# The MLP's up-projection as seven products of quarter blocks, with its outputs kept in DRAM

## The diff under test

The 4096 x 1024 up-projection runs as 8 groups of four feature blocks. In each, the weights (two feature halves, two halves of k) and the activations (two halves of k, two halves of the tokens) are 2 x 2 blocks, and seven products of such blocks (Strassen's algorithm in Winograd's form) replace eight. There are 14 products of 128 output features to a group, each 4 blocks of k x 3 x 2 matmuls of 264 columns. Sums of weight blocks are made on VectorE, and products that several outputs share are copied from PSUM and added there. Four sums of activations are made once, before and during the first group. The results, squared, go to a DRAM scratch tensor by half blocks of 128 x 528; once all of the up-projection is done, the down-projection (32 blocks as before) reads them back through three buffers and splits them on ScalarE, VectorE and GpSimd. The diff, cut to its core:

```diff
+HT, QT = T // 2, T // 4
+NUP = DFF // (4 * P)
...
+        u_d = dram("u_scratch", [DFF // P, P, T])
...
+        X_B11, X_T1, X_B21, X_B22 = (tuple(x[:, n] for x in (xgH, xgL)) for n in range(4))
+        X_T2, X_T3, X_T4 = (tuple(x[:, n] for x in (xtH, xtL)) for n in range(3))
+        B_R, B_P, B_Q1, B_Q0 = (banks[:, 2 * n:2 * n + 2, 0:QT] for n in range(4))
+        raw_a = (Wraw[:, 1], room[:, 0:D].rearrange("p (k n) -> p k n", n=P))
+        raw_b = (Wraw[:, 0], room[:, 1088:1088 + D].rearrange("p (k n) -> p k n", n=P))
+        K1, K2 = slice(0, 4), slice(4, 8)
+        s_a, s_b = ([up_s[:, 2 * i + x].rearrange("p (k n) -> p k n", n=P) for i in range(2)] for x in range(2))
+        fill_c = fill[:].rearrange("p s t -> p (s t)")[:, 0:HT]
+        cblk = [up_c[:, n] for n in range(4)] + [fill_c]
+        t_g, t_2, t_4 = tx[:], fill_c, cblk[3]
+        u_in = (tx[:], room[:, 0:HT], room[:, HT:T])
+        ugH, ugL = (x[:].rearrange("p s k c -> p (s k c)").rearrange("p (k t) -> p k t", t=T) for x in (xgH, xgL))
+
...
+        def ring(x, g):
+
+            r = (g + 2) % 4
+            return x[:, r // 2, 4 * (r % 2):4 * (r % 2) + 4]
+
...
+            def u_load(k):
+                q, half, m = k // 16, k // 8 % 2, k % 8
+                if k % 16 == 0:
+                    for x, per in enumerate((3, 1, 2, 1, 1)):
+                        sp.wait_ge(sem(f"u_out{x}"), upto(f"u_out{x}", 16 * per * (2 * q + 2)))
+                if k >= 3:
+                    x = "dve" if k % 2 else "pool"
+                    sp.wait_ge(sem(f"u_low_{x}"), upto(f"u_low_{x}", (k - 3) // 2 + 1))
+                sp.dma_start(u_in[k % 3], u_d[8 * q + m, :, HT * half:HT * half + HT]).then_inc(sem(f"u_loaded{k % 3}"), 16)
+
...
+            def up_low(d, p, src):
+                g = 14 * d + p
+                pool.wait_ge(sem("up_hi"), upto("up_hi", g + 1))
+                G.tensor_tensor(ring(WL, g), src, ring(WH, g).bitcast(F32), ALU.subtract).then_inc(sem("up_lo"), 1)
+
+            def xt_low(kt):
+                pool.wait_ge(sem("xt_hi"), upto("xt_hi", 3 * kt + 1))
+                G.tensor_tensor(X_T3[1][:, kt], t_g, X_T3[0][:, kt].bitcast(F32), ALU.subtract).then_inc(sem("xt_lo_pool"), 1)
+                pool.wait_ge(sem("xt_hi"), upto("xt_hi", 3 * kt + 3))
+                G.tensor_tensor(X_T4[1][:, kt], t_4, X_T4[0][:, kt].bitcast(F32), ALU.subtract).then_inc(sem("xt_lo_pool"), 1)
+
...
+            def up_high(d, p, src):
+                g = 14 * d + p
+                if g < 4:
+                    act.wait_ge(sem("d_done"), 3 * (N_MLP + g // 2))
+                else:
+                    act.wait_ge(sem("up_done"), upto("up_done", g - 3))
+                A.activation(ring(WH, g), src, ACT.Copy).then_inc(sem("up_hi"), 1)
+
+            def up_copy(d, p, bank, block):
+                act.wait_ge(sem("up_done"), upto("up_done", 14 * d + p + 1))
+                A.activation(in_banks(block), bank, ACT.Copy).then_inc(sem("up_copied"), 1)
+
+            def up_out(d, nth, x, n, half):
+                act.wait_ge(sem("up_scaled"), upto("up_scaled", 8 * d + nth + 1))
+                A.activation(cblk[x], cblk[x], ACT.Square).then_inc(sem("up_squared"), 1)
+                act.wait_ge(sem("up_squared"), upto("up_squared", 8 * d + nth + 1))
+                act.dma_start(u_d[n, :, HT * half:HT * half + HT], cblk[x]).then_inc(sem(f"u_out{x}"), 16)
+
+            def xt_g(kt):
+                if kt:
+                    act.wait_ge(sem("xt_lo_pool"), upto("xt_lo_pool", 2 * kt - 1))
+                A.activation(t_g, x1[:, kt, HT:T], ACT.Copy, scale=vec[:, NORM2 + kt:NORM2 + kt + 1]).then_inc(sem("xt_g"), 1)
+
+            def xt_high(kt):
+                for x, src in enumerate((t_g, t_2, t_4)):
+                    act.wait_ge(sem("xt_f"), upto("xt_f", 3 * kt + x + 1))
+                    A.activation((X_T3, X_T2, X_T4)[x][0][:, kt], src, ACT.Copy).then_inc(sem("xt_hi"), 1)
+
+            def u_high(k):
+                q = k // 16
+                act.wait_ge(sem(f"u_loaded{k % 3}"), upto(f"u_loaded{k % 3}", 16 * (k // 3 + 1)))
+                if k == 0:
+                    act.wait_ge(sem("up_done"), upto("up_done", 14 * NUP - 6))
+                elif k == 16:
+                    act.wait_ge(sem("up_done"), upto("up_done", 14 * NUP))
+                    act.wait_ge(sem("up_lo"), upto("up_lo", 14 * NUP))
+                    for x, per in enumerate((3, 1, 2, 1, 1)):
+                        act.wait_ge(sem(f"u_out{x}"), upto(f"u_out{x}", 16 * per * NUP))
+                elif k % 16 == 0:
+                    done(act, N_MLP + 8 * q - 9, 2)
+                A.activation(u_cols(u_of(q)[0], k), u_in[k % 3], ACT.Copy).then_inc(sem("u_high"), 1)
...
+                up_copy(d, 4, B_Q1, cblk[0])
+                up_high(d, 8, s_b[0])
+                kept_rows(*kept_at(3 * d + 1))
+
+                if d:
+                    act.wait_ge(sem("u_out3"), upto("u_out3", 16 * d))
+                else:
+                    act.wait_ge(sem("xt_lo_pool"), upto("xt_lo_pool", 8))
+                up_copy(d, 5, B_R, cblk[3])
...
+            def up_sum1(d, i):
+                dve.wait_ge(sem(f"raw_b{i}"), upto(f"raw_b{i}", 16 * (d + 1)))
+                if d:
+                    dve.wait_ge(sem("up_lo"), upto("up_lo", 14 * d - 10 + 4 * i))
+                else:
+                    done(dve, N_MLP - 1, 2)
+                V.tensor_tensor(s_a[i], raw_b[i][:, K1], raw_b[i][:, K2], ALU.add).then_inc(sem("s_made"), 1)
+
+            def up_sum2(d, i):
+                dve.wait_ge(sem(f"raw_a{i}"), upto(f"raw_a{i}", 16 * (d + 1)))
+                if d:
+                    dve.wait_ge(sem("up_lo"), upto("up_lo", 14 * d - 5 + i))
+                dve.wait_ge(sem("s_made"), upto("s_made", 8 * d + 4 * i + 1))
+                V.tensor_tensor(s_b[i], s_a[i], raw_a[i][:, K1], ALU.subtract).then_inc(sem("s_made"), 1)
+
+            def up_sum3(d, i):
+                V.tensor_tensor(raw_b[i][:, K1], raw_a[i][:, K1], raw_b[i][:, K1], ALU.subtract).then_inc(sem("s_made"), 1)
+
+            def up_sum4(d, i):
+                dve.wait_ge(sem("s_made"), upto("s_made", 8 * d + 4 * i + 2))
+                dve.wait_ge(sem("up_lo"), upto("up_lo", 14 * d + 2 + 4 * i))
+                V.tensor_tensor(s_a[i], raw_a[i][:, K2], s_b[i], ALU.subtract).then_inc(sem("s_made"), 1)
+
...
+            def up_add(d, p, nth, copies, bank, x):
+                dve.wait_ge(sem("up_done"), upto("up_done", 14 * d + p + 1))
+                dve.wait_ge(sem("up_copied"), upto("up_copied", 6 * d + copies))
+                V.tensor_tensor(in_banks(cblk[x]), in_banks(cblk[x]), bank, ALU.add).then_inc(sem("up_added"), 1)
+                dve.wait_ge(sem("up_added"), upto("up_added", 6 * d + nth))
+
+            def up_scale(x, half):
+                V.scalar_tensor_tensor(out=cblk[x], in0=cblk[x], scalar=0.0, in1=r_up[:, HT * half:HT * half + HT],
+                                       op0=ALU.max, op1=ALU.mult).then_inc(sem("up_scaled"), 1)
+
+            def up_last(d, p, bank, x, outs):
+                dve.wait_ge(sem("up_done"), upto("up_done", 14 * d + p + 1))
+                dve.wait_ge(sem(f"u_out{x}"), upto(f"u_out{x}", 16 * outs))
+                V.scalar_tensor_tensor(out=in_banks(cblk[x]), in0=bank, scalar=0.0, in1=in_banks(r_up[:, 0:HT]),
+                                       op0=ALU.max, op1=ALU.mult).then_inc(sem("up_scaled"), 1)
+
+            def xt_made(kt):
+                lo, hi = (vec[:, NORM2 + kt + 4 * x:NORM2 + kt + 4 * x + 1] for x in range(2))
+                dve.wait_ge(sem("xt_g"), kt + 1)
+                V.scalar_tensor_tensor(out=t_g, in0=x1[:, kt + 4, HT:T], scalar=hi, in1=t_g, op0=ALU.mult, op1=ALU.subtract).then_inc(sem("xt_f"), 1)
+                dve.wait_ge(sem("xt_f"), upto("xt_f", 3 * kt + 1))
+                V.scalar_tensor_tensor(out=t_2, in0=x1[:, kt, 0:HT], scalar=lo, in1=t_g, op0=ALU.mult, op1=ALU.add).then_inc(sem("xt_f"), 1)
+                dve.wait_ge(sem("xt_f"), upto("xt_f", 3 * kt + 2))
+                if kt:
+                    dve.wait_ge(sem("xt_lo_pool"), upto("xt_lo_pool", 2 * kt))
+                V.scalar_tensor_tensor(out=t_4, in0=x1[:, kt + 4, 0:HT], scalar=hi, in1=t_2, op0=ALU.mult, op1=ALU.subtract).then_inc(sem("xt_f"), 1)
+                dve.wait_ge(sem("xt_hi"), upto("xt_hi", 3 * kt + 2))
+                V.tensor_tensor(X_T2[1][:, kt], t_2, X_T2[0][:, kt].bitcast(F32), ALU.subtract).then_inc(sem("xt_lo_dve"), 1)
+
+            def u_low(k):
+                dve.wait_ge(sem("u_high"), upto("u_high", k + 1))
+                h, l = u_of(k // 16)
+                V.tensor_tensor(u_cols(l, k), u_in[k % 3], u_cols(h, k).bitcast(F32), ALU.subtract).then_inc(sem("u_low_dve"), 1)
+
+            up_sum3(0, 0)
+            up_sum4(0, 0)
+            xt_made(0)
+            up_sum1(0, 1)
+            up_sum2(0, 1)
+            up_sum3(0, 1)
+            xt_made(1)
```

(227 more changed lines are left out.)

235 lines of the change are left out of this document (200 added, 35 removed), and 3 rows, old and new, of the table LATER.

## The program it belongs to

```python
h2 = rms_norm(x, norm2)
x = x + jnp.square(jax.nn.relu(h2 @ w_up)) @ w_down
```

## Where the time went without the edit

| what | value |
|---|---|
| median of three runs | 1806.16 us |
| span of the profiled execution | 1805.7 us |
| TensorE (PE) busy | 1761.9 us, 98% |
| VectorE (DVE) busy | 730.7 us, 40% |
| ScalarE (ACT) busy | 611.4 us, 34% |
| GpSimd (POOL) busy | 488.6 us, 27% |
| mean granted clock of TensorE | 0.995 of full speed |
| HBM read, written | 134.14 MB, 48.15 MB |
| chain that ended last, share of PE | 91% |

### Profiler output for the unedited kernel

How to read it: one execution, slowest core, us unless ns; L and a number is a source line. 1 busy time by engine, 2 the same in 40 slices (tenths; PEclk the granted TensorE clock), 3 DMA queues, 4 the chain that set the end, 5 groups by cost and what they waited for, 6 DMA issues and landing times.

```text
span 1805.7 us, 32551 instructions
## 1 busy us (share of the span) xinstructions
PE 1761.9 (98%) x13848; PEld 1711.4 (95%) x13848; DVE 730.7 (40%) x1480; ACT 611.4 (34%) x1357; POOL 488.6 (27%) x296
## 2 busy tenths in 40 slices
PE   7999999999999999999999999999999999999997
PEld 6899999999999998898899999999999999999997
DVE  6933814616513133435762265213531253125323
ACT  6623533434334334444343333102320132013313
POOL 1131121311221111111354354323431243224510
PEclk9999999999999999999999999999999999999999
DMA  6333223313325435576443223111211121112212
GB/s 167 98 83 95 67 82 97 105 50 104 87 89 163 157 96 163 178 222 194 146 147 96 68 74 94 58 40 56 89 52 48 53 88 59 47 53 87 83 36 85
DMA packets 243053, 173.98 MB, mean 96 GB/s; under 512 B 20630, under 2 KB 232067, under 8 KB 242524
## 3 DMA queue, kind: packets, MB, share of 16 engines
q1 hardware_dynamic: 207580, 131.28, 24.9%
q10 hardware_dynamic: 35328, 40.62, 6.8%
HBM read 134.14 MB, written 48.15 MB: 101 GB/s over the span
## 4 chain that ended last, share of the span: by engine, by line
PE 91%; DVE 6%; issue 1%; ACT 1%; DMA 1%; POOL 0%; ACTq 0%; DVEq 0%; SPq 0%; POOLq 0%
PE dense L211 44%; PE dense L236 27%; PE dense L2221 5%; PE work L1536 2%; PE work L211 1%; PE work L1585 1%; PE work L1529 1%; PE work L1054 1%; PE work L1546 1%; DVE xs L378 1%; PE work L1159 1%; PE work L1146 0%; PE work L2169 0%; PE work L1156 0%; PE work L1179 0%
## 5 line engine op out<-in xcount | busy, mean ns | idle before, releaser
L200 POOL TENSOR_TENSOR WL<-Wraw,WH 128x1024 fp32r<-128x1024 f32 (+1 forms) x124 | 297.4, 2399 | 958.7 <-ACT WH L195 841.1
L236 PE MATMUL dense<-hH,WH 128*128 128x352 f32 x1104 | 369.7, 335 | 0.5 <-POOL WL L200 0.5
L236 PE MATMUL dense<-hH,WL 128*128 128x352 f32 x1104 | 356.0, 322 | 0.0
L236 PE MATMUL dense<-hL,WH 128*128 128x352 f32 x1104 | 355.1, 322 | 0.0
L211 PE MATMUL dense<-hH,WH 128*128 128x352 f32 x840 | 272.4, 324 | 0.0
L211 PE MATMUL dense<-hL,WH 128*128 128x352 f32 x840 | 269.3, 321 | 0.0
L211 PE MATMUL dense<-hH,WL 128*128 128x352 f32 x840 | 269.2, 321 | 0.0
L211 PE MATMUL dense<-gH,WH 128*128 128x352 f32 x768 | 247.5, 322 | 1.4 <-POOL WL L200 0.8
L211 PE MATMUL dense<-gL,WH 128*128 128x352 f32 x768 | 247.8, 323 | 0.0
L211 PE MATMUL dense<-gH,WL 128*128 128x352 f32 x768 | 247.8, 323 | 0.0
L195 ACT ACTIVATE WH<-Wraw 128x1024 fp32r<-128x1024 f32 (+1 forms) x125 | 129.8, 1038 | 260.9 <-PE dense L211 241.4
(11 more groups left out here) (364 smaller groups left out, 2462.5 us busy)
## 6 DMA issues: line engine op xcount, KB each, us to landing
Wraw<-in_w_in SPq DMA_DIRECT2D x51, 512.0 KB, 4.4
Wraw<-in_w_up SPq DMA_DIRECT2D x32, 512.0 KB, 4.0
Wraw<-in_w_down SPq DMA_DIRECT2D x32, 512.0 KB, 3.6
cache<-in_cache_win SPq DMA_DIRECT2D x20, 512.0 KB, 7.1
qkv_scratch<-fill ACTq DMA_DIRECT2D x54, 176.0 KB, 2.0
raw<-qkv_scratch SPq DMA_DIRECT2D x6, 1584.0 KB, 10.7
out_win_s<-in_cache_win ACTq DMA_DIRECT2D x16, 512.0 KB, 3.9
gb_scratch<-fill ACTq DMA_DIRECT2D x24, 176.0 KB, 3.4
```

The lines of the kernel that those rows point to most:

```text
L200: G.tensor_tensor(WL[:, s, 0:k], Wraw[:, s, 0:k], WH[:, s, 0:k].bitcast(F32), ALU.subtract).then_inc(sem("w_split"), 1)
L236: ins = PE.matmul(dense[t][:, 0:TN], w[:, s, k, :], x[:, k, TN * t:TN * t + TN], start=(k == 0 and i == 0), stop=(k == KD - 1 and i == 2))
```

## Forecast, written ahead of the run

The prediction took TensorE to bound the MLP; -37 (fewer matmul columns) + 3 (later groups' waits) + 19 (first group) + 7 (hand-over) = -8 us gave about 1798 us, with a range from 1779 to 1818 us.

## Timing with the edit

New time over old: 1.0041, so close to no change.

The kernel with the change takes 1815.35 us (median of 8 runs, 1811.27 to 1817.37); the kernel before took 1806.37 us beside it (8 runs, 1804.29 to 1809.48). The ratio is 1.0041, with a 95% interval of 1.0030 to 1.0053: slower by 0.4%. The profiled execution took 1813.6 us, its span is 1811.8 us.

A forecast was written before the change was run, and what follows sets the result against it.

The forecast's parts named there:

- fewer matmul columns: Up-projection on TensorE: 2688 matmuls of 264 columns take 330.4 us in place of 367.7 us, so 37 us come off.
- waits in the seven later groups: Steady groups of the up-projection: the work of VectorE and GpSimd fits closely, with 3 us of waits allowed over all.
- first group: Start of the up-projection: TensorE waits 19 us for sums of activations, reciprocal, root and a store.
- hand-over: Up- to down-projection: 16 half blocks return through three buffers; the second token tile needs all sixteen, put at 7 us.
- what a matmul of 264 columns costs: Up-projection on TensorE: 110.0 + 12.9 = 122.9 ns for each matmul.
- about 20 operations at 1 us: First group: VectorE's operations for the sums of activations, with ScalarE between them, before it adds the third product.
- The strongest way to the other side: VectorE and ScalarE waiting in turn cost 2 us in each of seven later groups, first group 25 us: about 1815 us.

## Review

### Why the prediction was wrong

The forecast was 1798 us, some 8 us faster; measured were 1815.35 us against 1806.37, 9 us slower. The main cause of the measured outcome: the seven products do save TensorE some 40 us, but at the two ends of the up-projection other engines hold it up for longer than that. The first group of products lasts 32.4 us longer than its matmuls, mostly because VectorE makes the sums of activations and a long reciprocal in one queue (18.1 and 8.0 us of it go when each is left out alone). At the hand-over to the down-projection the results come back from DRAM too slowly, which costs 16.2 us. With the sums of activations, all but 32 columns of the reciprocal and root, and the first 16 half blocks of the reading back left out, the kernel took 1769.77 us.

The sum, in the forecast's terms, from the MLP's first matmul to the end (products are counted from 0 in each group of 14; 122.1 ns is what a matmul of 264 columns took in the middle of the up-projection):

| term | forecast | measured | from |
|---|---|---|---|
| fewer matmul columns | -37 | -39.5 | 2688 x 122.1 ns = 328.2, against 367.7 |
| waits in the seven later groups | +3 | 0 | TensorE busy 276.0 of 276.0 us between the first group and the hand-over |
| first group | +19 | +32.4 | product 8 starts 55.8 us after product 0, 8 x 24 x 122.1 ns = 23.4 |
| hand-over | +7 | +16.2 | 763.1 against 746.9 us without reading back the first 16 half blocks |
| all else | 0 | -3.4 | from the first down matmul 386.4 us in that kernel, against 757.5 - 367.7 = 389.8 before |
| sum | -8 | +5.7 | 763.1 - 757.5 = 5.6 |

The last row is no gain of the down-projection: the 389.8 us hold 1.4 us of waits at the start of the MLP before and 1.9 us of matmuls that total the squares, and the like of them stands in the first group's 32.4 us after. Set against the kernel before, the first group thus costs some 29 us. (The profiled spans differ by 6.1 us and the medians by 9.0; the profiled execution, 1813.6 us, is one of the faster ones.)

- **That TensorE bounds the steady groups, and what a matmul of 264 columns costs, was right.** The forecast was 122.9 ns, from 146.7 ns for the 352 columns at 2.4 GHz and 12.9 ns for each; 122.1 ns were measured. VectorE (22 operations in 41 us) and GpSimd fit with room, where the forecast had them fit closely and allowed 3 us of waits: they were 45% and 51% busy, and no wait appeared.
- **The step that failed is the size of the first group's wait, "about 20 operations at 1 us" and 19 us in all.** The mechanism was the right one. TensorE's own waits in the first group sum to 20.8 us, which looks like the 19, but that is luck: another 2.0 us are the matmuls that total the squares, and the other 9.6 us are mostly matmuls at the low clock that ran ahead of those waits. With the clock held at 1.00 product 8 still started 53.9 us after product 0, 30.5 us later than its matmuls need, so other engines set nearly all of it.

  What was under-counted is VectorE's queue. Between 1050.4 and 1086.4 us VectorE ran 28 operations in 36 us, before the reciprocal even began. Besides the sums of activations there are the first two blocks' weight sums, the last low part of x1 and the reading of the squares, and some operations took 1.78 us in place of 0.77 beside a GpSimd subtraction. The twelve scaled operations in the sums took 17.3 us; at 0.77 us each they would take 9.2, so that this contention is worth some 8 us of the queue (an estimate from these rows; no run took it away). Without the sums of activations the kernel took 1794.89 us, 20.5 us less.

  Behind the queue stand 6.76 us of reciprocal and then, one after another, 6.34 us of root, scaling, square, store and two copies. With a reciprocal and root over 32 columns the kernel took 1805.59 us, 9.8 us less.
- **The hand-over was put at 7 us and cost 16.2.** The forecast counted only the wait of the second token tile. That wait alone was 8.6 us, until the last of the sixteen low parts was made; further, the low parts of what came back stood in VectorE's queue ahead of additions that the last products needed (a wait of 2.1 us), the first down block waited 0.7 us for its weights, and matmuls behind these waits ran at the low clock. Without this reading back the kernel took 1796.60 us.
- **The strongest way to the other side gave about 1815 us, which is the time, but not by its route.** It took 2 us in each of the seven later groups, which cost nothing, 25 us in the first, which was too little, and 7 us at the hand-over, also too little. That the sum met the measured time is luck.
- **The low clock, which the forecast didn't mention, isn't the missing part.** The granted clock fell from 1.00 to 0.50 during a wait of 5.3 us, and matmuls then took 220 ns in place of 122. With idle matmuls ahead of the waits the clock stayed at 1.00 and the kernel took 1813.64 us, a ratio of 1.0045 to the kernel before where the change alone has 1.0041.

The three waits of the hand-over sum to 11.5 of its 16.2 us; how the rest divides was not settled. No order of the same work that avoids the waits at either end was tried.

### What to carry to other kernels

A pipeline that gives TensorE less work must be costed at its two ends and not only in its steady part: list every operation that the queue of each other engine holds before the first result that TensorE waits for, in program order, setup (a reciprocal, a root, a store that a copy waits for) included. Results sent through DRAM cost nothing in the middle here, but a consumer that needs many of them at once pays for the turns of the buffers, and the splits of what returns push back the last operations of the producer. Before paying to keep TensorE's clock up, look at what ends the wait behind the slow matmuls: if it is another engine, the slow ones cost little (here under 1 us of the MLP).

### What the runs showed of the hardware

- The clock came down to 0.50 during a wait of 5.3 us and matmuls of 264 columns went from 122 to 220 ns, but almost none of it reached the kernel's time: holding it at 1.00 over the 60 us of the first group and the 35 us of the hand-over moved the MLP from 763.1 to 762.4 us. After the shorter wait of 2.1 us at the hand-over it came down only when matmuls had run again for some 1.3 us: the first of them started 122 ns apart, those from 1404.7 us on 220 ns.
- A reciprocal over 1056 columns took 6.75 us, where a scaled addition over 528 took 0.77: about 6.4 against 1.5 ns for a column. The Trainium skill says in "VectorE: DVE Perf Modes", section "First, the fixed hardware budget", that the reciprocal is an iterative division with a repeat count of 8; it gives no time for it there, and the trace shows a column 4.4 times as dear.
- One operation of VectorE over 528 columns took 0.77 us beside an idle GpSimd and 1.78 us beside one that had just started a subtraction of two SBUF tiles.
